# A decoder trunk on eight cores: two half-loads at the end change places, eighteen unread matmuls are added, and the weight stream is laid out by partition in DRAM

## The chip, the cores and the metric

The kernel runs on the 8 cores of one Trainium2 chip. Every core runs the same program on its own tokens and reads all the weights from its own copy in DRAM; the cores don't talk to each other. The metric is the device time of the slowest core, in microseconds, as the median over runs.

## The reference

One step of a conditioned decoder layer: a conditioning vector gives nine modulation rows, and three blocks follow, each on a normed and modulated `h`.

```python
mod = silu(c) @ w_ada + b_ada                       # 9 rows of 1024: shift, scale, gate x 3
x = x + 0.5 * gt1 * swiglu(rmsnorm(x, g_ffn1) * (1 + sc1) + sh1, w_ffn1_up, w_ffn1_down)
hm = rmsnorm(x, g_mix) * (1 + scm) + shm
a, g, p = split(hm @ w_in)                          # 512 columns each
v = silu(layernorm(causal_depthwise_conv(a * sigmoid(g), width=31)))
q = per_group_linear(trailing_means(p, windows=(2, 4, 8, 16)) - p) * pool_scale
x = x + gtm * (concat(v, q) @ w_out)
x = x + 0.5 * gt2 * swiglu(rmsnorm(x, g_ffn2) * (1 + sc2) + sh2, w_ffn2_up, w_ffn2_down)
y = rmsnorm(x, g_final)
```

D_MODEL is 1024, D_FF 2816, everything is float32. A core has 64 tokens of the prompt, 8 of its sample and a halo of 30, 102 rows in all (72 in the last block).

## The kernel before

All large weights are cut into 112 steps of 1 MiB (128 partitions x 2048 floats), and `STEPS` fixes their order: `ada` (a half of 512 columns of a modulation row's weights), `up` and `down` (a unit of 256 hidden columns has two up steps and one down step), `in` and `out` of the mixer. All engines walk through that list. SyncE loads step i into slot i % 9 of `w_raw` when PE has finished step i - 9 (`step_done`). In DRAM a step was a block of its own: `stream[i, p, :]`, with rows of 2048 floats and 64 floats of padding, so that its 128 rows stand 8448 bytes apart.

Precision comes from splitting. ScalarE rounds a step to `w_hi` (L623), VectorE makes the rest `w_lo` (L837), PE multiplies x_hi w_hi, x_lo w_hi, x_hi w_lo (L400, L403, L408). `ada` steps are not split: four matmuls of 32 rows in two passes each, eight records (L440). A whole unit of `ada` then goes through `cond_hi` on ScalarE (L706), `cond_rows` on VectorE (L854) and two matmuls that spread it over all tokens (`hand_out_mod`, L421 and L453), before ScalarE or VectorE takes it up into `mod`.

The last steps are `QUARTERED`: they are handled in quarters (c, k) of 512 columns each, L632 on ScalarE, L910 on VectorE, L490, L491 and L493 on PE. Before the change these are down 8, 9 and 10 of the second feed-forward block; down 8 is loaded whole (`LOADED_WHOLE`), the other two in four loads of 256 KiB. The second half (c = 1) of down 10 is multiplied unsplit (L498). When PE is done, VectorE and ScalarE make the residual, the final norm and the output.

`stay_awake` issues `row_everywhere` matmuls into `g_ps` whose result nobody reads (L421). `AWAKE_AT` says after which steps five of them stand. The mixer's stage holds the conversions `CONV_T_AT`, `POOL_T_AT` and `POOL_MIX_AT` on PE (L546, L556, L605) and the depthwise convolution on VectorE (L943, L950), with the `ada` steps of rows 6 and 7 between them.

Of the kernel before, what the change touches and what calls it, by code (L numbers as in the profile page):

```python
# [51 lines left out]
STEP_PITCH = STEP_N + 64  # L52
# [1125 lines left out]
```

## Time and profile before

| | us |
|---|---|
| median of 3 runs | 371.83 (371.82 to 373.73) |
| the profiled execution's own time | 373.78 |
| its span, slowest core (core 3) | 372.0 |
| spans of the 8 cores | 367.7 to 372.0 |
| PE busy / DVE busy / ACT busy on core 3 | 313.4 / 248.7 / 206.0 |

The span runs from the first to the last instruction of a core; the execution's own time holds 1.8 us more than the slowest span. Busy times of engines overlap. Matmuls are pipelined, so that a busy PE is not a PE at its peak.

### The profile page before, as it was taken

What the parts mean: (1) busy time and instruction counts of PE and PEld (TensorE: products, weight loads), DVE (VectorE), ACT (ScalarE), POOL (GpSimd) and SP (SyncE); (2) the same over time, 40 slices, a digit from 0 to 9 for tenths busy, and PEclk for the clock granted to TensorE, in tenths of its full rate; (3) what the DMA queues carried; (4) which work ended last, traced back from release to release, by engine and by line L of the source; (5) the groups of instructions that cost most, each with busy time, mean ns of one, the idle gap of its engine ahead of it and who ended that gap; (6) DMA issues with size and microseconds to landing.
All of it is one profiled execution on the core that took longest, in us unless ns stands there. A gap on an engine that the chain in (4) does not pass through costs nothing.

```text
span 372.0 us, 3726 instructions; the slowest of 8 cores (367.7 to 372.0 us)
## 1 busy us (share of the span) xinstructions
PE 313.4 (84%) x1389; PEld 173.4 (47%) x1389; DVE 248.7 (67%) x221; ACT 206.0 (55%) x234; POOL 2.1 (1%) x8
## 2 busy tenths in 40 slices
PE   0486649999999999764889788799899999999983
PEld 0011217666566666211546443465565555555541
DVE  1302436987787877312858894977879878888574
ACT  1053136677676666123477423593887666667464
POOL 0000000000000000000000000000000000000000
PEclk9999688999999999987899968979999999999998
DMA  7999999999999999999999999999999999999931
GB/s 193 318 331 336 334 344 332 343 341 334 342 343 330 349 327 349 344 340 339 344 330 347 345 335 337 339 342 337 341 336 341 338 344 342 341 332 337 312 125 32
DMA packets 18103, 119.44 MB, mean 321 GB/s; under 512 B 2199, under 2 KB 2455, under 8 KB 4006
## 3 DMA queue, kind: packets, MB, share of 16 engines
q1 hardware_dynamic: 17666, 118.62, 94.4%
q10 hardware_dynamic: 308, 0.36, 0.4%
q8 instruction: 11, 0.18, 0.2%
q0 software_dynamic: 112, 0.22, 0.2%
q14 instruction: 6, 0.05, 0.0%
HBM read 118.74 MB, written 0.52 MB: 321 GB/s over the span
## 4 chain that ended last, share of the span: by engine, by line
PE 41%; DMA 38%; DVE 11%; ACT 6%; issue 2%; SPq 1%; ACTq 0%; DVEq 0%
DMA w_raw<-stream 38%; PE main L408 11%; PE main L400 7%; PE main L403 7%; DVE w_lo L837 6%; ACT w_hi L623 5%; PE main L440 3%; PE acc L400 2%; PE acc L403 2%; PE acc L408 2%; DVE v L950 1%; DVE taps L943 1%; PE acc L493 1%; SPq L380 1%; DVE cond_rows L854 1%
## 5 line engine op out<-in xcount | busy, mean ns | idle before, releaser
L837 DVE TENSOR_TENSOR w_lo<-w_raw,w_hi 128x2048 fp32r<-128x2048 f32 x73 | 165.4, 2289 | 50.3 <-ACT w_hi L623 50.0
L623 ACT ACTIVATE w_hi<-w_raw 128x2048 fp32r<-128x2048 f32 x73 | 137.6, 1912 | 36.1 <-DMA w_raw<-stream 36.0
L400 PE MATMUL main<-w_hi,hm_hi 128*102 128x512 f32 (+1 forms) x200 | 80.2, 401 | 5.7 <-ACT w_hi L623 5.5
L403 PE MATMUL main<-w_hi,hm_lo 128*102 128x512 f32 (+1 forms) x200 | 79.5, 398 | 0.0
L440 PE MATMUL main<-w_raw,cond 128*32 128x512 f32 x288 | 47.5, 757 | 29.0 <-DMA w_raw<-stream 19.4
L408 PE MATMUL main<-w_lo,hm_hi 128*102 128x512 f32 (+1 forms) x200 | 57.2, 408 | 3.4 <-DVE w_lo L837 2.8
L400 PEld LDWEIGHTS main<-w_hi,hm_hi 128*102 128x102 f32 (+1 forms) x200 | 31.5, 157 | 23.9 <-issue 9.2
L408 PEld LDWEIGHTS main<-w_lo,hm_hi 128*102 128x102 f32 (+1 forms) x200 | 29.1, 158 | 27.7 <-DVE w_lo L837 16.8
L854 DVE SCALAR_TENSOR_TENSOR cond_rows<-main,con,cond_hi 128x512 fp32r<-128x512 f32 x18 | 13.5, 748 | 39.1 <-ACT cond_hi L706 39.1
L403 PEld LDWEIGHTS main<-w_hi,hm_lo 128*102 128x102 f32 (+1 forms) x200 | 31.6, 158 | 14.3
L440 PEld LDWEIGHTS main<-w_raw,cond 128*32 128x32 f32 x288 | 7.2, 121 | 49.2 <-DMA w_raw<-stream 23.7
L693 ACT ACTIVATE sil<-main 102x256 f32<-102x256 f32 (+1 forms) x22 | 8.4, 384 | 37.0 <-PE main L408 36.8
L400 PE MATMUL acc<-w_hi,hid_hi 128*102 128x512 f32 (+1 forms) x76 | 25.4, 417 | 4.0 <-ACT w_hi L623 4.0
L706 ACT ACTIVATE cond_hi<-main 128x512 fp32r<-128x512 f32 x18 | 10.6, 591 | 28.8 <-PE main L440 27.9
L403 PE MATMUL acc<-w_hi,hid_lo 128*102 128x512 f32 (+1 forms) x76 | 24.6, 405 | 0.0
L408 PE MATMUL acc<-w_lo,hid_hi 128*102 128x512 f32 (+1 forms) x76 | 21.2, 400 | 0.7 <-DVE w_lo L837 0.5
L716 ACT ACTIVATE mod<-main 102x512 f32<-102x512 f32 x12 | 7.1, 591 | 23.4 <-PE main L453 23.4
L421 PE MATMUL g_ps<-rows_split,onehot 128*102 128x512 f32 x51 | 15.5, 418 | 1.1 <-ACT g_rows L699 1.1
L408 PEld LDWEIGHTS acc<-w_lo,hid_hi 128*102 128x102 f32 (+1 forms) x76 | 11.6, 158 | 8.3 <-DVE w_lo L837 3.2
L403 PEld LDWEIGHTS acc<-w_hi,hid_lo 128*102 128x102 f32 (+1 forms) x76 | 12.3, 162 | 6.0
L400 PEld LDWEIGHTS acc<-w_hi,hid_hi 128*102 128x102 f32 (+1 forms) x76 | 11.0, 162 | 8.2 <-issue 4.9
L421 PEld LDWEIGHTS g_ps<-rows_split,onehot 128*102 128x102 f32 x51 | 8.1, 168 | 13.7 <-issue 7.4
(100 smaller groups left out, 229.2 us busy)
## 6 DMA issues: line engine op xcount, KB each, us to landing
w_raw<-stream SPq DMA_DIRECT2D x110, 1024.0 KB, 21.8
w_raw<-stream SPq DMA_DIRECT2D x8, 256.0 KB, 17.5
x<-x_in SPq DMA_DIRECT2D x1, 448.0 KB, 14.8
wp<-w_pool SPq DMA_DIRECT2D x1, 256.0 KB, 29.9
con<-consts SPq DMA_DIRECT2D x1, 210.0 KB, 9.9
y_out<-hm SPq DMA_DIRECT2D x1, 144.0 KB
y_out<-hm ACTq DMA_DIRECT2D x1, 144.0 KB
rows_raw<-row_vectors ACTq DMA_DIRECT2D x1, 128.0 KB, 9.7
```

What stands on the lines that cost most here:

```text
L380: sync.dma_start(w_raw[:, i % RAW_SLOTS], stream[i, :, 0:STEP_N]).then_inc(raw_ready[i % RAW_SLOTS], 16)
L400: nc.tensor.matmul(out[c], x_hi[kk], hi[:, kk, cols], start=start and kk == 0, stop=False)
L403: nc.tensor.matmul(out[c], x_lo[kk], hi[:, kk, cols], start=False, stop=False)
L408: ins = nc.tensor.matmul(out[c], x_hi[kk], lo[:, kk, cols], start=False, stop=stop and kk == k - 1)
L421: return nc.tensor.matmul(out[0:TOKENS], onehot[:, row:row + 1].broadcast_to([P, TOKENS]), rows_split[:], start=True, stop=stop)
L440: ins = nc.tensor.matmul(out[STRIP * k:STRIP * (k + 1)], cond[:, KH * h + k], w[:, k], start=h == 0, stop=h == 1)
L623: nc.scalar.activation(w_hi[:, n % HI_SLOTS], w_raw[:, i % RAW_SLOTS], ACT.Copy).then_inc(w_hi_ready, 1)
L693: nc.scalar.activation(sil[0:m, n % 2], tile_of(STEPS[i])[0:m, 0:HID], ACT.Silu).then_inc(sil_ready, 1)
L706: nc.scalar.activation(cond_hi[:], tile_of(STEPS[i]), ACT.Copy).then_inc(cond_rows_hi, 1)
L716: nc.scalar.activation(mod_row(s)[0:TOKENS, c * BANK:(c + 1) * BANK], tile_of(("ada", s, c, 0))[0:TOKENS], ACT.Copy, scale=1.0 if s in SHI ...
L837: nc.vector.tensor_tensor(w_lo[:, i % RAW_SLOTS], w_raw[:, i % RAW_SLOTS], w_hi[:, n % HI_SLOTS].bitcast(F32), ALU.subtract).then_inc(w_lo ...
L854: nc.vector.scalar_tensor_tensor(cond_rows[:, u % 2], tile_of(("ada", s, c, 0)), con[:, C_REST:C_REST + 1], cond_hi[:].bitcast(F32), ALU.mult,
```

## The change

Three things. The order of the end alternates: `ada 8,1,0`, down 9, `ada 8,1,1`, down 10, and down 8 becomes an ordinary split step; the last hand-out moves behind the first quarter of down 10. `stay_awake` comes at five more places of the mixer. And the stream's DRAM tensor is laid out by partition: all 112 rows of a partition stand behind each other, with 64 floats of tail, so that the 128 rows of one load stand (112 x 2048 + 64) x 4 = 917,760 bytes apart and the next load's row begins where this one's ends. The bytes that are loaded and the shapes of the loads in SBUF are the same.

```diff
-STEP_PITCH = STEP_N + 64
+ROW_TAIL = 64
...
             if j >= 2:
-                if f and j == FF_UNITS - 1:
-                    out.append(between[0])
                 out.append(("down", f, j - 2))
-        return out + between[f:] + [("down", f, FF_UNITS - 2), ("down", f, FF_UNITS - 1)]
+        tail = [("down", f, FF_UNITS - 2), ("down", f, FF_UNITS - 1)]
+        return out + ([between[0], tail[0], between[1], tail[1]] if f else between + tail)
...
-QUARTERED = tuple(("down", 1, FF_UNITS - n) for n in (3, 2, 1))
-LOADED_WHOLE = 1
+QUARTERED = (("down", 1, FF_UNITS - 2), ("down", 1, FF_UNITS - 1))
...
-AWAKE_AT = {AT["ada", 6, 1, 1]: 2 * COLS, AT["ada", 7, 0, 1]: 2 * COLS + 1, AT["ada", 7, 1, 1]: 3 * COLS}
+AWAKE_AT = {AT["ada", 6, 1, 1]: 2 * COLS, AT["ada", 7, 0, 0]: 2 * COLS + 1, AT["ada", 7, 0, 1]: 2 * COLS + 1,
+            AT["ada", 7, 1, 0]: 3 * COLS, AT["ada", 7, 1, 1]: 3 * COLS}
...
+            stream_row = stream[:, 0:N_STEPS * STEP_N].rearrange("p (i n) -> p i n", i=N_STEPS)
...
-                            sync.dma_start(to, stream[i, :, of]).then_inc(quarter_ready[n][2 * c + k], 16)
+                            sync.dma_start(to, stream_row[:, i, of]).then_inc(quarter_ready[n][2 * c + k], 16)
                 else:
-                    sync.dma_start(w_raw[:, i % RAW_SLOTS], stream[i, :, 0:STEP_N]).then_inc(raw_ready[i % RAW_SLOTS], 16)
+                    sync.dma_start(w_raw[:, i % RAW_SLOTS], stream_row[:, i]).then_inc(raw_ready[i % RAW_SLOTS], 16)
...
+                        if last and (c, k) == (0, 0):
+                            hand_out_mod(*LAST_UNIT)
...
-                if step in (("ada", 3, 0, 1), ("ada", 8, 1, 0)):
-                    turn_hidden(int(step[1] == 8), FF_UNITS - 1)
+                if step in (("ada", 3, 0, 1), ("down", 1, FF_UNITS - 3)):
+                    turn_hidden(int(kind == "down"), FF_UNITS - 1)
                 if i == CONV_T_AT:
+                    stay_awake(2 * COLS, 3)
...
                 if i == POOL_T_AT:
+                    stay_awake(2 * COLS, 3)
...
                 if i == POOL_MIX_AT:
+                    stay_awake(2 * COLS, 2)
...
-    out = np.zeros((N_STEPS, P, STEP_PITCH), np.float32)
+    out = np.zeros((P, N_STEPS * STEP_N + ROW_TAIL), np.float32)
...
-        out[i, :, 0:STEP_N] = rows_by_chunk(w).reshape(P, STEP_N)
+        out[:, i * STEP_N:(i + 1) * STEP_N] = rows_by_chunk(w).reshape(P, STEP_N)
```

PE, the end of the second feed-forward block before the change, from the transpose of hidden unit 9 on (the L440 rows are the two `ada` halves of row 8; L490, L491 and L493 are a quarter, of which four stand between the two L440 rows, and here the last is shown):

```order
L537 MATMUL turn<-con,hidden 128x72 x2
L440 MATMUL main<-w_raw,cond 32x512 x4
L537 MATMUL turn<-con,hidden 128x72 x2
...
L490 MATMUL acc<-w_hi,hid_hi 72x512
L491 MATMUL acc<-w_hi,hid_lo 72x512
L493 MATMUL acc<-w_lo,hid_hi 72x512
L440 MATMUL main<-w_raw,cond 32x512 x4
```

The same place of the change (L398, L401 and L406 are an ordinary split step, here down 8; L438 is `ada`, L488, L489 and L491 are a quarter):

```order
L537 MATMUL turn<-con,hidden 128x72 x2
L398 MATMUL acc<-w_hi,hid_hi 72x512 x2
L401 MATMUL acc<-w_hi,hid_lo 72x512 x2
L398 MATMUL acc<-w_hi,hid_hi 72x512 x2
L401 MATMUL acc<-w_hi,hid_lo 72x512 x2
L406 MATMUL acc<-w_lo,hid_hi 72x512 x4
L537 MATMUL turn<-con,hidden 128x72 x2
L438 MATMUL main<-w_raw,cond 32x512 x4
```

Down 8 now stands ahead of the last hidden unit's transpose and of the first `ada` half. Before, four quarters (down 9) stood between the second `ada` half and the hand-out (L421, L453), and two more behind it. After the change PE's last rows, from the second `ada` half on, are these:

```order
L438 MATMUL main<-w_raw,cond 32x512 x4
L488 MATMUL acc<-w_hi,hid_hi 72x512
L489 MATMUL acc<-w_hi,hid_lo 72x512
L491 MATMUL acc<-w_lo,hid_hi 72x512
L419 MATMUL main<-rows_split,onehot 102x512
L451 MATMUL main<-cond_rows,hand_out 102x512
L488 MATMUL acc<-w_hi,hid_hi 72x512
L489 MATMUL acc<-w_hi,hid_lo 72x512
L491 MATMUL acc<-w_lo,hid_hi 72x512
L496 MATMUL acc<-w_raw,hid_whole 72x512 x2
```

Only one quarter stands now between that half and the hand-out (L419, L451), and one more before the whole pair. SyncE's last loads of the change follow the same order:

```order
L378 DMA w_raw<-stream 128x2048 x100
L376 DMA w_raw<-stream 128x512 x4
L378 DMA w_raw<-stream 128x2048
L376 DMA w_raw<-stream 128x512 x4
L380 DMA y_out<-hm 72x512
```

Before, the eight loads of 128 x 512 stood together at the end. On PE in the mixer (`g_ps` rows are the unread matmuls), the change has this between the pooling transpose and row 7's second half:

```order
L419 MATMUL g_ps<-rows_split,onehot 102x512 x3
L556 MATMUL turn<-con,pool_tok 128x72 x4
L438 MATMUL main<-w_raw,cond 32x512 x4
L419 MATMUL g_ps<-rows_split,onehot 102x512 x2
L608 MATMUL turn<-pooled,wp 128x72 x4
L438 MATMUL main<-w_raw,cond 32x512 x12
```

Before, the two groups of `g_ps` rows in this piece were not there and the rest stood in the same order.

## Rows read from the trace of the kernel before

**Rows 1.** The page: granted clock, DMA share (tenths) and rate in 40 slices.

```profile
PEclk9999688999999999987899968979999999999998
DMA  7999999999999999999999999999999999999931
GB/s 193 318 331 336 334 344 332 343 341 334 342 343 330 349 327 349 344 340 339 344 330 347 345 335 337 339 342 337 341 336 341 338 344 342 341 332 337 312 125 32
```

**Rows 2.** Stretches of 50 us: core 0's, then two of core 3's.

```profile
core 0: us, PE busy (x) PEld busy (x) DVE busy (x) ACT busy (x) POOL busy (x), PEclk, DMA share, GB/s
100.00:150.00 50.00, 48.91 (x207) 31.74 (x206) 40.34 (x28) 32.31 (x28) 0.00 (x0) 1.00 1.00 344
...
0.00:50.00 50.00, 26.19 (x116) 5.73 (x116) 12.30 (x27) 12.95 (x24) 1.06 (x6) 0.93 0.95 306
...
200.00:250.00 50.00, 43.53 (x197) 23.84 (x196) 41.11 (x31) 26.46 (x39) 1.01 (x2) 0.83 1.00 338
```

**Rows 3.** The page: splits of whole steps, and the stream's loads.

```profile
L837 DVE TENSOR_TENSOR w_lo<-w_raw,w_hi 128x2048 fp32r<-128x2048 f32 x73 | 165.4, 2289 | 50.3 <-ACT w_hi L623 50.0
L623 ACT ACTIVATE w_hi<-w_raw 128x2048 fp32r<-128x2048 f32 x73 | 137.6, 1912 | 36.1 <-DMA w_raw<-stream 36.0
...
w_raw<-stream SPq DMA_DIRECT2D x110, 1024.0 KB, 21.8
w_raw<-stream SPq DMA_DIRECT2D x8, 256.0 KB, 17.5
```

**Rows 4.** Short stretches near core 3's end, columns as in rows 2.

```profile
350.00:353.00 3.00, 3.00 (x20) 1.44 (x18) 0.78 (x3) 0.56 (x2) 0.00 (x0) 1.00 0.98 292
...
357.00:359.00 2.00, 2.00 (x13) 0.61 (x12) 1.09 (x2) 0.26 (x1) 0.00 (x0) 1.00 0.14 55
```

**Rows 5.** The chain that ended last, core 3: start, us, what.

```profile
326.17 0.47 PE acc L400 x2
...
334.87 0.46 PE acc L400 x2
```

**Rows 6.** Waits, 285 to 352 us: first of core 0, then of core 3.

```profile
ACT w_hi L623 <- DMA w_raw<-stream: 17.5, 15, 2.4
...
ACT sil L693 <- PE main L408: 19.1, 7, 2.8
```

**Rows 7.** Spans and mean granted clock of the cores.

```profile
core 0: 370.8 us, clock 0.950
...
core 3: 372.0 us, clock 0.942
```

**Rows 8.** Timeline and one stretch of core 3 in the mixer: start, us, instruction.

```profile
216.09 1.74 PE L556 MATMUL turn<-con,pool_tok 117*128 117x72 f32 x8 [0.69 <-ACT pool_tok L780]
217.76 1.94 PE L440 MATMUL main<-w_raw,cond 128*32 128x512 f32 x8
...
226.75 1.40 PE L421 MATMUL g_ps<-rows_split,onehot 128*102 128x512 f32 x5
...
229.77 0.75 DVE L854 SCALAR_TENSOR_TENSOR cond_rows<-main,con,cond_hi 128x512 fp32r<-128x512 f32 x1 [4.48 <-ACT cond_hi L706]
...
217.00:226.00 9.00, 9.00 (x44) 3.61 (x43) 8.07 (x7) 2.41 (x7) 0.00 (x0) 0.50 1.00 337
```

**Rows 9.** Timeline of core 3 from the last up step to PE's end.

```profile
351.02 1.09 PE L408 MATMUL main<-w_lo,hm_hi 128*72 128x512 f32 x4
...
354.38 3.70 DVE L910 TENSOR_TENSOR w_lo<-w_raw,w_hi 128x512 fp32r<-128x512 f32 x6
...
354.50 0.43 PE L490 MATMUL acc<-w_hi,hid_hi 128*72 128x512 f32 x1 [0.99 <-ACT w_hi L632]
...
357.61 1.06 PE L440 MATMUL main<-w_raw,cond 128*32 128x512 f32 x8
...
358.74 0.60 ACT L706 ACTIVATE cond_hi<-main 128x512 fp32r<-128x512 f32 x1 [1.79 <-PE main L440]
...
359.37 0.75 DVE L854 SCALAR_TENSOR_TENSOR cond_rows<-main,con,cond_hi 128x512 fp32r<-128x512 f32 x1 [1.28 <-ACT cond_hi L706]
...
363.62 1.88 PE L498 MATMUL acc<-w_raw,hid_whole 128*72 128x512 f32 x4
```

More of the change, by code:

```diff
@@ L105 @@
 LAST_OF_FFN1, LAST_OF_MIXER = AT["down", 0, FF_UNITS - 1], AT["out", len(OUT_PAIRS) - 1]
+LAST_UNIT = (N_MOD - 1, COLS - 1)
 LATE_UNITS = ((5, 0), (6, 0), (6, 1), (7, 0), (7, 1), (8, 0))
 HANDED_OUT = {i + (2 if step[1:3] in LATE_UNITS else 1): step[1:3]
-              for i, step in enumerate(STEPS) if step[0] == "ada" and step[3] == 1}
+              for i, step in enumerate(STEPS) if step[0] == "ada" and step[3] == 1 and step[1:3] != LAST_UNIT}
 ROWS_LO_AT = {i + (step[1:3] == (6, 0)): step[1:3] for i, step in enumerate(STEPS) if step[0] == "ada" and step[3] == 1}
-TAKEN_UP = {i + is_split(i): unit for i, unit in HANDED_OUT.items() if unit != (N_MOD - 1, COLS - 1)}
+TAKEN_UP = {i + is_split(i): unit for i, unit in HANDED_OUT.items()}
 SPLIT_STEPS = [i for i in range(N_STEPS) if is_split(i)]
@@ L623, in split_hi, with hi_quarter @@
                 nc.scalar.activation(w_hi[:, n % HI_SLOTS], w_raw[:, i % RAW_SLOTS], ACT.Copy).then_inc(w_hi_ready, 1)
-            def hi_quarters(n, halves=range(COLS)):
-                act.wait_ge(step_done, SPLIT_STEPS[len(SPLIT_STEPS) + n - HI_SLOTS] + 1)
-                for c in halves:
-                    for k in range(2):
-                        if quarter_split(n, c):
-                            act.wait_ge(*quarter_landed(n, c, k))
-                            nc.scalar.activation(quarter_of_hi(n, c, k), quarter(n, c, k)[0],
-                                                 ACT.Copy).then_inc(quarter_hi, 1)
+            def hi_quarter(n, c, k):
+                if (c, k) == (0, 0):
+                    act.wait_ge(step_done, SPLIT_STEPS[len(SPLIT_STEPS) + n - HI_SLOTS] + 1)
+                act.wait_ge(*quarter_landed(n, c, k))
+                nc.scalar.activation(quarter_of_hi(n, c, k), quarter(n, c, k)[0], ACT.Copy).then_inc(quarter_hi, 1)
             steps_split = [0]
@@ L736, in _ @@
                         root(0)
-                    if h == 1 and (s, c) != (N_MOD - 1, COLS - 1):
+                    if h == 1 and (s, c) != LAST_UNIT:
                         hi_cond_rows(i, s, c)
@@ L752, in _ @@
                         hi_hidden(step[1], step[2] - 1)
-                if step in (("ada", 3, 0, 1), ("ada", 8, 1, 0)):
-                    hi_hidden(int(step[1] == 8), FF_UNITS - 1)
-                if step in (QUARTERED[0], QUARTERED[2]):
-                    hi_quarters(QUARTERED.index(step))
-                if step == QUARTERED[1]:
-                    hi_quarters(1, [0])
-                    hi_cond_rows(i - 1, N_MOD - 1, COLS - 1)
-                    hi_quarters(1, [1])
-                if step == QUARTERED[2]:
-                    copy_mod(N_MOD - 1, COLS - 1)
+                if step in (("ada", 3, 0, 1), ("down", 1, FF_UNITS - 3)):
+                    hi_hidden(int(kind == "down"), FF_UNITS - 1)
+                if step == QUARTERED[0]:
+                    for c in range(COLS):
+                        hi_quarter(0, c, 0)
+                        hi_quarter(0, c, 1)
+                if step == QUARTERED[1]:
+                    hi_quarter(1, 0, 0)
+                    hi_cond_rows(i - 1, *LAST_UNIT)
+                    hi_quarter(1, 0, 1)
+                    copy_mod(*LAST_UNIT)
                 if step == ("down", 0, FF_UNITS - 1):
@@ L899, in lo_hidden, with lo_quarter @@
                                         ALU.subtract).then_inc(turn_lo, 1)
[L901 to L911 removed]
+            def lo_quarter(n, c, k):
+                w, lo, _ = quarter(n, c, k)
+                dve.wait_ge(quarter_hi, 4 * n + 2 * c + k + 1)
+                nc.vector.tensor_tensor(lo, w, quarter_of_hi(n, c, k).bitcast(F32), ALU.subtract).then_inc(quarter_lo, 1)
             def up_times_gate(i, f, j):
@@ L987, in _ @@
                         lo_hidden(step[1], step[2] - 1)
-                if step in (("ada", 3, 0, 1), ("ada", 8, 1, 0)):
-                    lo_hidden(int(step[1] == 8), FF_UNITS - 1)
-                if step == ("ada", 8, 1, 0):
+                if step in (("ada", 3, 0, 1), ("down", 1, FF_UNITS - 3)):
+                    lo_hidden(int(kind == "down"), FF_UNITS - 1)
+                if step == ("down", 1, FF_UNITS - 3):
                     nc.vector.tensor_copy(hid_whole[:], turned(T_HID[1] + FF_UNITS - 1, 2, KEPT)).then_inc(
                         hid_whole_ready, 1)
-                if step in (QUARTERED[0], QUARTERED[2]):
-                    lo_quarters(QUARTERED.index(step))
+                if step == QUARTERED[0]:
+                    for c in range(COLS):
+                        lo_quarter(0, c, 0)
+                        lo_quarter(0, c, 1)
                 if step == QUARTERED[1]:
-                    lo_quarters(1, [0])
-                    lo_cond_rows(N_MOD - 1, COLS - 1)
-                    lo_quarters(1, [1])
+                    lo_quarter(1, 0, 0)
+                    lo_cond_rows(*LAST_UNIT)
+                    lo_quarter(1, 0, 1)
                 if step == ("down", 0, FF_UNITS - 1):
```

19 lines of the change are left out of this document (3 added, 16 removed).

## The prediction, made before the change was run

> **What bounds the kernel now.** I read the page first. Its digit rows say that the 16 DMA engines are busy nine tenths or more in every slice from the second to the 38th, and that they move 318 to 349 GB/s in slices 2 to 37, of which 2 is the lowest [rows 1]. The same table by long stretches gives the DMA share as 1.00 and the rate as 338 and 344 GB/s, whether PE is busy 43.5 us of 50 (core 3, 200 to 250 us) or 48.9 (core 0, 100 to 150 us) [rows 2]. So the weights' stream sets the pace: 110 loads of 1 MiB and eight of 256 KiB, 112 MiB or 117.4 MB [rows 3]. At 340 GB/s that is 345 us; the first 50 us at 306 GB/s [rows 2] and 1.3 MB of other transfers make some 355 us of it, and the DMA share falls to 0.14 between 357 and 359 us [rows 4]. One per cent of rate is therefore worth about 3.5 us of time, which is more than anything else in this change can be worth.
>
> The second question is how far the arithmetic hangs behind the stream. In the second feed-forward block a unit is three loads. The chain shows the same matmuls of two successive units at 326.17 and 334.87 us, so a unit of arithmetic takes 8.70 us [rows 5]; three loads of 1.049 MB at 340 GB/s take 9.25 us. Arithmetic is 6% faster than data there, so a backlog shrinks by 0.55 us per unit. On core 0 ScalarE waits 17.5 us for the stream in that block: it has caught up. On core 3 it waits for PE alone, and no row names the stream: that core never catches up, and it is the slowest (372.0 us against 370.8) [rows 6, 7]. It got its backlog in the mixer. There eight records of L440 take 1.94 us at 217.76, and they take 1.06 us at 357.61 [rows 8, 9]: from 217 to 226 us the granted clock is 0.50, the lower level of 1.2 GHz [rows 8], after a stretch in which PE had waited for the pooling tokens and for DVE. DVE then waits 4.48 us for the modulation row (L854 at 229.77) before it may go on with the convolution [rows 8].
>
> The last stretch is a chain of its own. From the end of the last up step (352.1 us on core 3) PE runs to 365.5 us, 13.4 us: two ada half-units of 1.06, ten split quarters of about 0.69 (three matmuls of 0.23 each), the hand-out of two matmuls, 0.47, the whole pair of 1.88, some transposes, and some 1.5 us of waits. After PE's end 6.4 us follow (two residual halves, the norm, the store), which the change doesn't touch [rows 9].
>
> **The change part by part.** My sum is made against the profiled execution: span 372.0, time 373.78, so 1.8 us lie outside the span [rows 7]. The median of the runs shown is 371.83, some 2 us shorter than the profiled one; the forecast is the median plus the differences.
>
> *1, the order of the end.* The order of loads becomes up, down 8, ada, down 9 in quarters, ada, down 10 in quarters. PE's matmuls are the same in number. What moves: down 8 is split whole on ACT (1.91 us) and DVE (2.29 us) [rows 3], ahead of time like every other step, instead of in four quarters (on DVE six of them take 3.70, 0.62 each, and the first cannot start before the hidden units are turned) [rows 9]. PE goes from the last up step straight into it, so that the waits before and in the first quarters (0.99 for L632 [rows 9], the transposes' 0.8 in front of it in part) disappear: a gain of 1.1 to 1.5 us. Against this, the last ada half now lands later and its chain is bare: L440's end, cond_hi 0.60, cond_rows 0.75, hand-out 0.47, with only one quarter (0.69) to fill it, where four quarters (2.8 us) covered it before. I walk it from 352.1: transpose 0.3, down 8 2.8, transpose 0.3, ada 1.06, four quarters at DVE's pace to 359.8, ada to 360.8, cond_hi to 361.5, cond_rows to 362.3, hand-out to 362.8, last quarter to 363.3, whole pair to 365.2. So PE ends at 365.2 instead of 365.5. On a core that has caught up, the last load has to land first: four quarter loads (0.77 us each at 340 GB/s) lie behind that ada half, so that its chain and the whole pair end about 3 us after the last landing; core 3's PE stood some 6 us behind the stream's end. **Minus 0.3 us**, with bounds of minus 1.5 (all waits gone, nothing new bare) and plus 1.5 (the ada chain fully bare). The wait that DVE puts on top is counted in: lo of down 8 comes ahead of `hidden` of the last unit.
>
> *2, the unread matmuls.* Eighteen more rows_split matmuls into g_ps, which nobody reads. Five of them take 1.40 us at the upper clock, about 0.25 each and a tail [rows 8], so together 4.4 us, and 7.7 at the lower. Eight stand where PE waits anyhow: three (0.72 us) before L546 and three before L556, where it waits 0.69 us for the tokens [rows 8], and two before the pooled map, where it waits for ACT too. The ten others stand between two ada halves of the same unit, in a stretch where PE of core 3 is idle 6.5 us of 50 [rows 2]. In return the clock should stay at its upper level there: the eight records at 217.76 lose 0.9 us, and the 24 behind them in the same state up to three times that, and most of DVE's wait of 4.48 hangs on them. For core 3 that is 2 to 3 us less backlog, and since that core stands some 1.2 us behind core 0 at the end, it is worth at most those 1.2 us: then core 0, at the data's pace, is the slowest. Without the cover ten matmuls cost 2.4 us of backlog, most of which the 6% of surplus takes back before the end. **Minus 0.4 us**, between minus 1.2 and plus 1.0.
>
> *3, the place of the rows.* Packets stay as they are: 128 rows of 8 KiB per load, the same queue and the same number of issues. Only the addresses change: a load's rows stood 8448 bytes apart, in one stretch of 1.03 MiB, and now they stand 917,760 bytes apart, with the next load's row right behind each. No row of this trace has such a load, so the cost is bounded by the rates that occur: from the lowest slice of the steady part, 327 GB/s (minus 3.8%, plus 13.7 us), to the highest, 349 (plus 2.6%, minus 9 us), and 292 GB/s in a stretch of 3 us near the end as an outer mark [rows 1, 4]. The nearest row is the steady rate itself. It is the same within 2% in stretches in which the slot releases and the loads beside it differ. I take **0**, since nothing in the packets changes, and keep both ends.
>
> A rule speaks against this part. This trace has a pitch of 8448 bytes at 338 and 344 GB/s, and no larger pitch [rows 2]. The Trainium skill, DMA: Bandwidth & Descriptors, section Latency and other measured facts, tells of copies of 128 rows that fall from 214 GB/s to 207 at a row pitch of 512 KiB and further at larger powers of two, where a pad of 192 bytes did not help and one of 4 KiB did. 917,760 is 7 x 131,072 + 256, a pad of the useless kind on a multiple of 128 KiB. By its 3.3% at 512 KiB the estimate would be plus 11.7 us, 383 us; by the trace's steady rate the sum stays at 371. No run here shows the large pitch yet.
>
> Sum: 371.8 - 0.3 - 0.4 + 0 = **371.1 us**.
>
> **The rivals.** A: slower, since the rows of one load lie far apart. Sixteen DMA engines, and sixteen more of the neighbour core, now read from as many distant places at once, each moving by 896 KiB from row to row, where they walked together through one MiB. Every visit to such a place brings 8 KiB and no more. For it speaks that the rate is the one thing without slack, so that any loss is passed on in full; against it that each row is still 8 KiB long. At 333 GB/s (2% less) it gives +7 us, 378; at the 327 of the lowest slice 384. It decides from a loss of 0.7% (338 GB/s), which takes back parts 1 and 2 and 1.9 us more. The rule above is this mechanism with a larger price.
>
> B: faster, since the places are spread. If the engines of one load now stand in each other's way, because the whole load lies in one MiB, spreading helps. At 345 GB/s it gives minus 5 us, 366. The page's best slices (349 twice) show that more than 340 can be had for 9 us [rows 1]. The arithmetic caps it: at 8.70 us per unit [rows 5] it takes a rate of 361, so that the floor is about 360.
>
> C: parts 1 and 2 do nothing, or cost 1 us, and the layout nothing: 371.8 to 373. It ends within the same half per cent as my forecast.
>
> **How the numbers follow.** What a measurement of this kernel can tell from no change is about 0.5%, 1.9 us. Unchanged rate, with A and B outside (my forecast with C): 0.38. A: 0.35, of which a third is over 3%. B: 0.27. From these: faster 0.27, same 0.38, slower 0.35. The range reaches into both rivals: low 363 (rate up by 2.4%), high 383 (rate down by 3.4%), with about 0.05 below and 0.12 above. The likeliest case by itself has 369.5 to 373.
>
> **What would show it.** The GB/s of the 50 us stretches from 50 to 345 us: 338 to 344 again for the forecast, under 337 on all cores for A, over 344 for B. Part 2: no 1.2 GHz stretch between 205 and 235 us on any core, L440 at about 0.13 us per record there, and rows of waits for the stream on core 3's ScalarE in the second block. Part 1: PE without a gap after the last up step, an idle place of 1 us or more before the last L453's group, and PE's end 13.1 us after the last up step. The prediction is wrong if the rate moves by over 0.7%, or if the unread matmuls sit on the path of the mixer and starve the slots so that the DMA share falls below 0.98.

## The result and the profile after

The changed kernel takes **373.57 us** (median of 16 runs, 372.66 to 374.79) against 372.14 (371.19 to 373.73, 16 runs) for the kernel before on the same chip. The ratio is **1.0031, 95% interval 1.0017 to 1.0046**: slower by 0.3%, 1.2 us. The forecast was 0.7 us faster, 371.1. The change of time lies inside the half per cent that I had called no difference; 16 runs of each kernel resolve it all the same. The profiled execution took 372.94 us with a span of 371.1 on its slowest core, 3.

The page after, in the same digit rows as [rows 1], and its loads as in [rows 3]:

```profile
PEclk9997869888989888995899999999999999999998
DMA  7999999999999999999999999999999999999951
GB/s 187 322 336 321 337 343 333 351 341 321 337 336 340 332 345 340 337 347 332 331 327 344 342 346 319 351 337 339 341 336 336 328 345 343 349 339 331 336 182 32
...
w_raw<-stream SPq DMA_DIRECT2D x110, 1024.0 KB, 21.5
w_raw<-stream SPq DMA_DIRECT2D x8, 256.0 KB, 20.9
```

Long and short stretches of core 3, columns as in [rows 2]:

```profile
217.00:226.00 9.00, 8.01 (x59) 3.79 (x62) 8.34 (x7) 2.48 (x8) 0.18 (x1) 1.00 0.99 337
357.00:359.00 2.00, 2.00 (x13) 1.08 (x15) 1.21 (x3) 0.24 (x1) 0.00 (x0) 1.00 0.41 160
...
100.00:150.00 50.00, 50.00 (x204) 36.51 (x203) 39.85 (x28) 32.79 (x28) 0.00 (x0) 0.85 1.00 338
200.00:250.00 50.00, 43.41 (x227) 24.49 (x226) 41.34 (x31) 26.72 (x39) 1.01 (x2) 1.00 1.00 339
300.00:345.00 45.00, 44.44 (x195) 25.83 (x194) 37.29 (x26) 31.31 (x26) 0.00 (x0) 1.00 1.00 341
```

The stream still sets the pace: its share is 1.00 in the three long stretches shown, at 338 to 341 GB/s, where [rows 2] have 338 and 344. Nothing in these rates stands out: over all cores and all stretches of some 50 us from 50 to 345 us they are 334 to 342, before 334 to 344. The mean from 50 to 345 us is 338 GB/s; the experiments below show what it is without the new layout. From 217 to 226 us the granted clock of core 3 is 1.00, where [rows 8] had 0.50. From 100 to 150 us it is 0.85 while PE is busy without a break, and the same table shows 1.00 on core 0 before [rows 2]. That did not move the data: the 61st load lands at 200.3 us (mean of the cores), before at 200.4. All 16 executions of the changed kernel have such a lower clock, 0.91 to 0.92 as a mean over span and cores, where the experiments e1 to e5 have 0.95. Whether that is part of its 1.2 us is not shown: the executions of the kernel before that stand beside it have no clocks on record, and its profiled one has 0.94 to 0.97. Between 357 and 359 us the DMA share is 0.41, before 0.14 [rows 4]: the data end later.

The waits from 285 to 352 us of core 3 and of core 0, columns as in [rows 6]:

```profile
ACT sil L693 <- PE main L406: 13.0, 8, 2.7
DVE w_lo L838 <- ACT w_hi L626: 12.9, 13, 1.8
ACT w_hi L626 <- DMA w_raw<-stream: 8.7, 11, 1.5
```

```profile
ACT sil L693 <- PE main L406: 18.6, 8, 2.7
...
ACT w_hi L626 <- DMA w_raw<-stream: 2.7, 3, 1.3
```

In [rows 6] core 3 never waited for the stream and core 0 did for 17.5 us. Now core 3 waits 8.7 us and core 0 only 2.7. In this execution the core that lagged has been helped, and a core that had caught up has lost its slack. The spans have drawn together [rows 7]:

```profile
core 0: 370.7 us, clock 0.931
core 1: 368.8 us, clock 0.940
...
core 3: 371.1 us, clock 0.916
```

The chain that ended last on core 3 (start, us, what) now goes through the stream:

```profile
315.57 0.46 PE acc L398 x2
...
324.26 0.47 PE acc L398 x2
...
338.88 20.54 DMA w_raw<-stream
359.50 0.64 ACT w_hi L633
360.20 0.57 issue
360.77 0.76 DVE cond_rows L855
361.57 0.48 PE main L419
362.98 1.73 PE acc L496 x4
```

A unit of arithmetic is 8.69 us, as before (8.70). But the last long piece ahead of the end is a load that lands at 359.4 us. What follows it, the first quarter of down 10, the conditioning row and the hand-out, is the part that the new order left bare.

Core 3 from the last up step to PE's end, start and us first, in answer to [rows 9]:

```profile
350.30 1.14 PE L406 MATMUL main<-w_lo,hm_hi 128*72 128x512 f32 x4 [0.17 <-DVE w_lo L838]
...
352.79 0.61 PE L401 MATMUL acc<-w_hi,hid_lo 128*72 128x512 f32 x2
353.55 1.15 PE L406 MATMUL acc<-w_lo,hid_hi 128*72 128x512 f32 x4
...
355.71 2.50 DVE L906 TENSOR_TENSOR w_lo<-w_raw,w_hi 128x512 fp32r<-128x512 f32 x4
...
358.91 0.16 PEld L438 LDWEIGHTS main<-w_raw,cond 128*32 128x32 f32 x8 [0.41 <-DMA w_raw<-stream]
358.91 1.06 PE L438 MATMUL main<-w_raw,cond 128*32 128x512 f32 x8
359.50 0.63 ACT L633 ACTIVATE w_hi<-w_raw 128x512 fp32r<-128x512 f32 x1 [2.27 <-DMA w_raw<-stream]
360.04 0.60 ACT L706 ACTIVATE cond_hi<-main 128x512 fp32r<-128x512 f32 x1
...
360.27 0.43 PE L488 MATMUL acc<-w_hi,hid_hi 128*72 128x512 f32 x1 [0.30 <-ACT w_hi L633]
...
361.57 0.48 PE L419 MATMUL main<-rows_split,onehot 128*102 128x512 f32 x1 [0.21 <-DVE cond_rows L855]
...
362.81 1.88 PE L496 MATMUL acc<-w_raw,hid_whole 128*72 128x512 f32 x4
```

The last up step ends at 351.4 and PE at 364.7, 13.2 us, against 13.4 before. As means over the cores these distances are 12.9 and 13.6 us.

### The profile page after: what moved, and what is told of

Read it like the earlier page. It is cut to its first block, busy times and chain, and to the rows that moved or that the text cites. A ratio compares the mean times of both kernels' runs of the same rounds, so it can differ in the third digit from the quotient of the medians.

```text
span 371.1 us, 3755 instructions; the slowest of 8 cores (368.8 to 371.1 us)
## 1 busy us (share of the span) xinstructions
PE 316.9 (85%) x1407; PEld 180.2 (49%) x1407; DVE 248.9 (67%) x218; ACT 206.4 (56%) x231; POOL 2.3 (1%) x8
## 4 chain that ended last, share of the span: by engine, by line
PE 47%; DMA 31%; DVE 9%; ACT 7%; issue 3%; SPq 1%; ACTq 0%
DMA w_raw<-stream 31%; PE main L406 12%; PE main L398 10%; PE main L401 10%; DVE w_lo L838 5%; ACT w_hi L626 4%; PE acc L406 4%; PE acc L398 4%; PE acc L401 3%; PE g_ps L419 1%; DVE taps L938 1%; PE main L438 1%; ACT L647 1%; PE turn L537 1%; DVE v L945 1%
## 5 line engine op out<-in xcount | busy, mean ns | idle before, releaser
L838 DVE TENSOR_TENSOR w_lo<-w_raw,w_hi 128x2048 fp32r<-128x2048 f32 x74 | 167.9, 2290 | 51.9 <-ACT w_hi L626 51.7
L626 ACT ACTIVATE w_hi<-w_raw 128x2048 fp32r<-128x2048 f32 x74 | 140.4, 1914 | 39.1 <-DMA w_raw<-stream 38.9
L398 PE MATMUL main<-w_hi,hm_hi 128*102 128x512 f32 (+1 forms) x200 | 82.0, 410 | 4.6 <-ACT w_hi L626 4.6
L401 PE MATMUL main<-w_hi,hm_lo 128*102 128x512 f32 (+1 forms) x200 | 81.6, 408 | 0.0
L438 PE MATMUL main<-w_raw,cond 128*32 128x512 f32 x288 | 45.9, 728 | 28.0 <-DMA w_raw<-stream 18.2
L406 PE MATMUL main<-w_lo,hm_hi 128*102 128x512 f32 (+1 forms) x200 | 57.9, 413 | 2.9 <-DVE w_lo L838 2.6
L398 PEld LDWEIGHTS main<-w_hi,hm_hi 128*102 128x102 f32 (+1 forms) x200 | 32.7, 164 | 23.6 <-issue 8.8
L406 PEld LDWEIGHTS main<-w_lo,hm_hi 128*102 128x102 f32 (+1 forms) x200 | 31.3, 164 | 24.1 <-DVE w_lo L838 11.6
L401 PEld LDWEIGHTS main<-w_hi,hm_lo 128*102 128x102 f32 (+1 forms) x200 | 32.8, 164 | 14.7
L855 DVE SCALAR_TENSOR_TENSOR cond_rows<-main,con,cond_hi 128x512 fp32r<-128x512 f32 x18 | 13.5, 748 | 36.0 <-ACT cond_hi L706 36.0
L398 PE MATMUL acc<-w_hi,hid_hi 128*102 128x512 f32 (+1 forms) x80 | 28.0, 435 | 2.7 <-ACT w_hi L626 2.7
L438 PEld LDWEIGHTS main<-w_raw,cond 128*32 128x32 f32 x288 | 6.7, 117 | 46.3 <-DMA w_raw<-stream 24.2
L401 PE MATMUL acc<-w_hi,hid_lo 128*102 128x512 f32 (+1 forms) x80 | 27.0, 421 | 0.0
L406 PE MATMUL acc<-w_lo,hid_hi 128*102 128x512 f32 (+1 forms) x80 | 23.5, 420 | 0.1
L419 PE MATMUL g_ps<-rows_split,onehot 128*102 128x512 f32 x69 | 20.7, 415 | 2.4 <-ACT g_rows L699 2.4
L419 PEld LDWEIGHTS g_ps<-rows_split,onehot 128*102 128x102 f32 x69 | 10.9, 167 | 17.1 <-issue 10.0
L406 PEld LDWEIGHTS acc<-w_lo,hid_hi 128*102 128x102 f32 (+1 forms) x80 | 13.5, 171 | 7.1 <-DVE w_lo L838 0.9
L401 PEld LDWEIGHTS acc<-w_hi,hid_lo 128*102 128x102 f32 (+1 forms) x80 | 13.7, 172 | 6.5
L398 PEld LDWEIGHTS acc<-w_hi,hid_hi 128*102 128x102 f32 (+1 forms) x80 | 12.4, 174 | 8.0 <-issue 4.4
```

The lines of the kernel that those rows point to most:

```text
L398: nc.tensor.matmul(out[c], x_hi[kk], hi[:, kk, cols], start=start and kk == 0, stop=False)
L401: nc.tensor.matmul(out[c], x_lo[kk], hi[:, kk, cols], start=False, stop=False)
L406: ins = nc.tensor.matmul(out[c], x_hi[kk], lo[:, kk, cols], start=False, stop=stop and kk == k - 1)
L419: return nc.tensor.matmul(out[0:TOKENS], onehot[:, row:row + 1].broadcast_to([P, TOKENS]), rows_split[:], start=True, stop=stop)
L438: ins = nc.tensor.matmul(out[STRIP * k:STRIP * (k + 1)], cond[:, KH * h + k], w[:, k], start=h == 0, stop=h == 1)
L626: nc.scalar.activation(w_hi[:, n % HI_SLOTS], w_raw[:, i % RAW_SLOTS], ACT.Copy).then_inc(w_hi_ready, 1)
```

## Experiments

Each ratio is to the kernel before on the same chip, with its 95% interval. "Cores' mean" is the mean over the 8 cores of the span, less the same mean of the kernel before beside it; it moves less than the slowest core.

### The three parts by themselves

`e1` puts the new layout alone into the kernel before, `e2` is the change with the old layout, `e3` the alternating end alone, `e4` the 18 unread matmuls alone. The edits are the lines of the change's diff, by part.

> The kernel before with the new place of the rows alone (128 rows of a load 917,760 bytes apart); order of the end and unread matmuls as before. Theory 1, the rows' place costs the time (each DMA engine visits a new far place for every 8 KiB row): ratio 1.003 to 1.006, and fewer DMA packets run at their shortest time. Theory 2, the end and the unread matmuls cost it: ratio 1.000 within 0.0015.

> The changed kernel with the stream laid out by step again, rows of a load 8448 bytes apart. Theory 1 (the rows' place): ratio 0.995 to 1.000, the forecast's small gain of 0.7 us. Theory 2 (the end or the unread matmuls): ratio 1.003 again, with a granted clock or a backlog in the mixer that is no better than before.

> Only the alternating end, by-step layout, unread matmuls as before. By the forecast's sum minus 0.3 us, ratio 0.999, and PE's end 13.1 us after its last up step where it was 13.4. If the bare ada chain costs more than the waits that go, ratio 1.001 to 1.004 and a larger distance. Theory 1 expects no loss here.

> Only the eighteen unread matmuls in the mixer, everything else as before. By the forecast minus 0.4 us, ratio 0.999, with the granted clock at its upper level from 205 to 235 us. If they stand on the mixer's path, ratio 1.001 to 1.004, and the second feed-forward block begins later and keeps that delay to the end. Theory 1 expects no loss here.

| | ratio | cores' mean, us |
|---|---|---|
| e1, layout | 1.0033 [1.0017, 1.0049] | +1.3 |
| e2, end and unread | 1.0019 [1.0001, 1.0038] | +0.8 |
| e3, end | 0.9990 [0.9975, 1.0005] | -0.3 |
| e4, unread | 1.0040 [1.0024, 1.0055] | +1.3 |

Only the end moves as forecast, by an amount whose interval holds no change. The unread matmuls, forecast at minus 0.4 us, cost 0.4%, and the layout, forecast at nothing, 0.3%. The three single results add up to +0.6%, twice what the whole change costs.

### The unread matmuls, eight and ten

`e5` has only the eight that stand ahead of the transposes and of the pooled map; `e6` only the ten, five between the two `ada` halves of unit 14 and five between those of unit 15.

```diff
                 if i == CONV_T_AT:
+                    stay_awake(2 * COLS, 3)
                 if i == POOL_T_AT:
+                    stay_awake(2 * COLS, 3)
                 if i == POOL_MIX_AT:
+                    stay_awake(2 * COLS, 2)
```

```diff
-AWAKE_AT = {AT["ada", 6, 1, 1]: 2 * COLS, AT["ada", 7, 0, 1]: 2 * COLS + 1, AT["ada", 7, 1, 1]: 3 * COLS}
+AWAKE_AT = {AT["ada", 6, 1, 1]: 2 * COLS, AT["ada", 7, 0, 0]: 2 * COLS + 1, AT["ada", 7, 0, 1]: 2 * COLS + 1,
+            AT["ada", 7, 1, 0]: 3 * COLS, AT["ada", 7, 1, 1]: 3 * COLS}
```

> The kernel before with only the eight unread matmuls that stand ahead of the three transposes and maps (3, 3 and 2). Theory U, the ten between two ada halves are the loss: here the modulation row of unit 13 comes 1.5 us earlier, nothing behind it later, the second block begins about 1 us earlier, ratio 0.996 to 1.000. Rival, any added matmul delays the mixer: ratio 1.001 to 1.003.

> The kernel before with only the ten unread matmuls that stand between two ada halves of units (7,0) and (7,1). Theory U: the cond_rows of these two units come 1.2 and 2.4 us later, and so do the convolution's last sum and the first up step; ratio 1.003 to 1.007, all of the loss of the eighteen and more. Rival, the loss is spread over all eighteen: ratio 1.001 to 1.003.

The eight: 0.9984 [0.9960, 1.0007], cores' mean -0.3 us. The ten: **1.0092 [1.0065, 1.0118]**, +2.5 us. The ten cost more than the 1.003 to 1.007 expected of them. The place can be read on VectorE of core 0, where each unit's conditioning row is made (units 13, 14 and 15). The kernel before:

```profile
226.85 0.75 DVE L854 SCALAR_TENSOR_TENSOR cond_rows<-main,con,cond_hi 128x512 fp32r<-128x512 f32 x1 [1.55 <-ACT cond_hi L706]
232.37 0.74 DVE L854 SCALAR_TENSOR_TENSOR cond_rows<-main,con,cond_hi 128x512 fp32r<-128x512 f32 x1
237.22 0.74 DVE L854 SCALAR_TENSOR_TENSOR cond_rows<-main,con,cond_hi 128x512 fp32r<-128x512 f32 x1
```

With the eight:

```profile
226.01 0.75 DVE L857 SCALAR_TENSOR_TENSOR cond_rows<-main,con,cond_hi 128x512 fp32r<-128x512 f32 x1 [1.55 <-ACT cond_hi L709]
231.52 0.75 DVE L857 SCALAR_TENSOR_TENSOR cond_rows<-main,con,cond_hi 128x512 fp32r<-128x512 f32 x1
235.66 0.74 DVE L857 SCALAR_TENSOR_TENSOR cond_rows<-main,con,cond_hi 128x512 fp32r<-128x512 f32 x1
```

With the ten, and two of the groups of five on PE:

```profile
226.69 0.75 DVE L855 SCALAR_TENSOR_TENSOR cond_rows<-main,con,cond_hi 128x512 fp32r<-128x512 f32 x1 [3.07 <-ACT cond_hi L707]
235.64 0.75 DVE L855 SCALAR_TENSOR_TENSOR cond_rows<-main,con,cond_hi 128x512 fp32r<-128x512 f32 x1 [3.36 <-ACT cond_hi L707]
240.98 0.74 DVE L855 SCALAR_TENSOR_TENSOR cond_rows<-main,con,cond_hi 128x512 fp32r<-128x512 f32 x1
```

```profile
228.70 2.20 PE L422 MATMUL g_ps<-rows_split,onehot 128*102 128x512 f32 x5 [1.95 <-ACT g_rows L700]
...
236.14 1.40 PE L422 MATMUL g_ps<-rows_split,onehot 128*102 128x512 f32 x5 [0.44 <-ACT g_rows L700]
```

The row of unit 14 comes 3.3 us later than before and VectorE waits 3.36 us for it. The five matmuls are only part of that. `stay_awake` waits until ScalarE has copied the last gains out of `g_ps`, and at the new place that copy is not done: PE stands 1.95 us. A matmul that nobody reads has a wait of its own, and all real work behind it in PE's queue waits too.

Not all of this wait is new. The kernel before had one for the same copy behind the next `ada` half, and it had some room at the second of the two places. First a row of core 3, then one of core 0:

```profile
231.79 1.41 PE L421 MATMUL g_ps<-rows_split,onehot 128*102 128x512 f32 x5 [1.09 <-ACT g_rows L699]
```

```profile
233.70 1.06 PE L440 MATMUL main<-w_raw,cond 128*32 128x512 f32 x8 [1.73 <-DMA w_raw<-stream]
```

The first wait is 0.5 to 1.1 us over the cores, so that the 1.95 us hold some 0.9 to 1.4 of new standing. Between the halves of unit 14, PE had an idle place on two cores (0.3 and 0.4 us) and none over 0.15 us on six; between those of unit 15 it had 0 to 1.7 us, 0.7 on the mean.

The changed kernel has the same waits (PE, then VectorE, core 3):

```profile
217.49 1.06 PE L438 MATMUL main<-w_raw,cond 128*32 128x512 f32 x8
...
228.95 1.41 PE L419 MATMUL g_ps<-rows_split,onehot 128*102 128x512 f32 x5 [1.95 <-ACT g_rows L699]
...
234.82 1.40 PE L419 MATMUL g_ps<-rows_split,onehot 128*102 128x512 f32 x5 [0.44 <-ACT g_rows L699]
```

```profile
226.93 0.75 DVE L855 SCALAR_TENSOR_TENSOR cond_rows<-main,con,cond_hi 128x512 fp32r<-128x512 f32 x1 [1.55 <-ACT cond_hi L706]
234.31 0.75 DVE L855 SCALAR_TENSOR_TENSOR cond_rows<-main,con,cond_hi 128x512 fp32r<-128x512 f32 x1 [1.79 <-ACT cond_hi L706]
```

The eight L438 at 217.49 take 1.06 us instead of 1.94 and unit 13 comes at 226.93 instead of 229.77 [rows 8]: the gain of the clock is there. It is gone one unit later.

On other cores the ten bring a clock loss of their own. Core 0 of the change, PE, and a stretch with columns as in [rows 2]:

```profile
227.76 1.89 PE L419 MATMUL g_ps<-rows_split,onehot 128*102 128x512 f32 x5 [1.95 <-ACT g_rows L699]
229.58 1.94 PE L438 MATMUL main<-w_raw,cond 128*32 128x512 f32 x8
...
228.50:231.50 3.00, 3.00 (x12) 0.55 (x10) 2.84 (x3) 0.00 (x0) 0.00 (x0) 0.50 0.99 344
```

PE stands 1.95 us, and 0.6 us after that the granted clock falls to 0.50, the lower level of 1.2 GHz, for some 3.5 us. These rows take 1.89 and 1.94 us where core 3 takes 1.41 and 1.06. That happens on five of the eight cores of the change, on five in e4, four in e2 and six in e6; the same wait passes without it on the others. It is also why the first group in the rows of e6 above takes 2.20 us and the second 1.40. One can count the cores that have a stretch at 0.50 between 205 and 235 us, in one execution of each run. Without any of the eighteen they are 3 to 6 of 8, at 214 to 227 us (3 before, 5 in e1, 4 in e3). With the eight but not the ten they are none in e5, e12 and e18 and one in e17. So the eight do remove the old low stretch, whichever cores it falls on, and the ten put a new one behind it.

As means over the cores, in us:

| | unit 13 | unit 14 | unit 15 | first up step, block 2 | last up step ends |
|---|---|---|---|---|---|
| before | 227.1 | 232.6 | 236.9 | 259.9 | 349.8 |
| e5, the eight | 225.6 | 231.1 | 235.3 | 258.2 | 348.6 |
| e6, the ten | 227.2 | 235.8 | 241.1 | 263.5 | 352.2 |
| e4, all 18 | 225.3 | 233.6 | 239.0 | 261.4 | 350.0 |
| the change | 225.9 | 234.2 | 239.6 | 262.0 | 350.9 |

The kernel before was profiled in an execution of 373.78 us, 2 us above its median, so its row is late by itself. From e5 to e4 the ten are added: 3.2 us at the first up step, of which the block takes back 1.8, and 1.4 are left at its end. That is the loss of e4. e6 ends later still, since it has the ten's losses without the eight's gain. How the 3.2 us divide into the matmuls, the longer wait and the clock is not shown by a run of its own.

### The layout: how far, or to which address

If rows far apart cost time because they are far apart, the tail behind a row must not matter. `e7` has no tail (pitch 917,504 bytes), `e8` one of 4 KiB (921,600); both are e1 otherwise.

```diff
-ROW_TAIL = 64
+ROW_TAIL = 0       # e7; 1024 in e8
```

> The layout by partition alone, without the tail: rows of a load 917,504 bytes apart, seven times 128 KiB exactly. If equal low address bits of the rows are what costs, it is slower than with the tail (over 1.005, and packets longer); if the distance alone is, ratio 1.003 like with the tail.

> The layout by partition alone with a tail of 4096 bytes: rows 921,600 bytes apart. If the tail of 256 bytes left the rows on the same places of the memory and 4 KiB part them, ratio 1.000 and the packets' durations as with the by-step layout; if the distance alone costs, ratio 1.003.

e7: 1.0001 [0.9974, 1.0027]; e8: 0.9983 [0.9959, 1.0007]; the intervals overlap. Equal address bits should have made e7 the worst, over 1.005 and with longer packets, and it is not: its cores' mean is +0.5 us against +1.3 in e1. So e1 was run again (`e9`), with blocks of four steps (`e10`, rows 33,024 bytes apart) and a pitch of exactly 1 MiB (`e11`) beside it, then `e13` (e1 once more) beside `e14` (e8 once more), with 1 MiB + 256 bytes (`e15`) and 1 MiB + 4 KiB (`e16`).

```diff
-STEP_PITCH = STEP_N + 64
+NEAR = 4                                             # e10
+ROW_PITCH = NEAR * STEP_N + 64
...
-                    sync.dma_start(w_raw[:, i % RAW_SLOTS], stream[i, :, 0:STEP_N]).then_inc(raw_ready[i % RAW_SLOTS], 16)
+                    sync.dma_start(w_raw[:, i % RAW_SLOTS], stream[i // NEAR, :, (i % NEAR) * STEP_N:(i % NEAR + 1) * STEP_N]).then_inc(raw_ready[i % RAW_SLOTS], 16)
...
```

```diff
-ROW_TAIL = 64
+ROW_TAIL = 16 * STEP_N             # e11; + 64 in e15, + 1024 in e16
```

> The layout by partition alone with its tail of 256 bytes (pitch 917,760), once more, to stand on one chip beside the two that follow. Theory 1: 1.003 again, and the mean over the cores 1.3 us above that of before. Rival, the first measurement was that chip's: 1.000.

> Blocks of four steps: four successive rows of a partition behind each other, the 128 rows of one load 33,024 bytes apart (4 x 8192 + 256). If what costs is that a row's neighbours in memory belong to other loads, ratio 1.003 and about half of the packets at their shortest time; if it is the far distance, ratio 1.000 and two thirds of them.

> The layout by partition with a tail of 128 KiB, so that the rows of a load stand exactly 1 MiB apart. If it is equal address bits that cost, this is the worst pitch so far: ratio 1.02 or more and longer packets. If only the spread over places costs, ratio 1.003.

> Layout by partition alone with its tail of 256 bytes, on one chip with the next three. Theory 1b (address bits of the rows): ratio 1.002 to 1.004, cores on average 1.2 us above before. Rival (distance alone): the same as the tail of 4 KiB beside it.

> Layout by partition alone with a tail of 4096 bytes. Theory 1b: ratio 0.998 to 1.000, at least 0.6 us less than the tail of 256 bytes on the average of the cores. Rival (distance alone): no difference from it.

> Rows of a load 1 MiB + 256 bytes apart (pitch 1 MiB took 511 us). Theory 1b with the skill's figure, that a pad of 192 bytes does not help: still over 450 us. Rival, any pad parts the rows: 373 to 380 us.

> Rows of a load 1 MiB + 4 KiB apart. Theory 1b: the loss of the 1 MiB pitch is gone, 371 to 376 us, since 128 rows spread over 512 KiB of low addresses. Rival, the distance counts: at least as slow as the tail of 256 bytes on 896 KiB, 374 us and more.

| rows of a load apart, bytes | ratio | cores' mean, us |
|---|---|---|
| 33,024 (e10) | 0.9967 [0.9940, 0.9994] | -0.4 |
| 917,504 (e7) | 1.0001 [0.9974, 1.0027] | +0.5 |
| 917,760 (e1, e9, e13) | 1.0033, 1.0009 [0.9980, 1.0038], 1.0037 [1.0022, 1.0052] | +1.3, +1.2, +1.5 |
| 921,600 (e8, e14) | 0.9983, 1.0004 [0.9990, 1.0018] | +0.3, +0.6 |
| 1,048,576 (e11) | **1.3694** [1.3643, 1.3745] | +139 |
| 1,048,832 (e15) | **1.3566** [1.3536, 1.3597] | +132 |
| 1,052,672 (e16) | 1.0018 [1.0001, 1.0035] | +0.8 |

Core 5 of e11 and core 0 of e16, from 100 to 150 us, columns as in [rows 2]:

```profile
100.00:150.00 50.00, 37.82 (x143) 22.85 (x144) 27.75 (x18) 23.17 (x19) 0.00 (x0) 0.97 1.00 237
```

```profile
100.00:150.00 50.00, 48.15 (x201) 31.10 (x202) 40.13 (x28) 32.20 (x27) 0.00 (x0) 1.00 0.98 339
```

The two differ by 4 KiB in a pitch of a mebibyte, and by 102 GB/s. The DMA engines are as busy in the one as in the other, so the time is inside the packets: an 8 KiB packet takes 530 ns on the mean in e11, 534 in e15, 384 in e16. So the address bits of the pitch decide over the loss at 1 MiB, since the distance is all but the same in the three.

The loss of 0.3% at 917,760 bytes is another matter, and the runs show two things about it. First, the mean rate from 50 to 345 us is 340 to 341 GB/s in e2 to e6 and e12 with rows 8448 bytes apart, and 340 in e10 and e18 with 33,024. It is 338 to 339 in every run with rows 896 KiB and more apart whose stream is not collapsed: e1, e7, e8, e9, e13, e14, e16, e17 and the change. This half of a per cent comes with the large distance, whatever the tail. In the runs with no tail or one of 4 KiB (e7, e8, e14, e16) the cores' mean is 0.3 to 0.8 us above that of before.

Second, the tail of 256 bytes costs more than that, +1.2 to +1.5 us in e1, e9 and e13, and its packets are longer: 386.4 to 386.9 ns on the mean, against 383 in e7, e8 and e14, and 382 to 383 in e2 to e6. Side by side on one chip, e13 has 386.8 ns and 373.53 us, and e14 383.3 ns and 372.44 us: the 4 KiB tail gives over half of the loss back. But no tail at all gives back as much (e7, +0.5 us), although its rows stand on exact multiples of 128 KiB. So the account by equal address bits, which holds at 1 MiB, is not shown here, and why 256 bytes are the worst of the three stays open.

Of the 8 KiB packets, 65% take at most 312 ns with the old layout (309 is the commonest time), 51% in e1, e13 and the change, 52% in e7, 54% in e8 and e14, 58% in e10. The profiled execution of the kernel before, which was a late one, has 385 ns and 339 GB/s, between the two groups. So one execution alone does not tell them apart; the groups rest on eight and nine, one of each run.

### Both together

`e12` is the alternating end and the eight on the old layout, `e17` the change without the ten, `e18` the same as e12 on blocks of four.

```diff
-AWAKE_AT = {AT["ada", 6, 1, 1]: 2 * COLS, AT["ada", 7, 0, 0]: 2 * COLS + 1, AT["ada", 7, 0, 1]: 2 * COLS + 1,
-            AT["ada", 7, 1, 0]: 3 * COLS, AT["ada", 7, 1, 1]: 3 * COLS}
+AWAKE_AT = {AT["ada", 6, 1, 1]: 2 * COLS, AT["ada", 7, 0, 1]: 2 * COLS + 1, AT["ada", 7, 1, 1]: 3 * COLS}
```

> By-step layout, the alternating end and the first eight unread matmuls, without the ten others: what the single runs point to. From e3 (0.999) and e5 (0.998): ratio 0.994 to 0.998, first up step of the second block at 258 us.

> The changed kernel without the ten unread matmuls between two ada halves; the layout by partition stays. If the layout's data are late by themselves, removing the ten gives less than it did by step: ratio 0.999 to 1.002. If losses add up, 0.997 to 0.999 (1.0031 less the 0.4 to 0.9 per cent of the ten).

> Alternating end, the eight unread matmuls and blocks of four steps (rows of a load 33,024 bytes apart). From 0.9971 (end and eight) and 0.9967 (blocks of four): 0.993 to 0.997; if both only take back the same lateness, 0.997.

| | ratio | median, us | first up step, block 2 | last landing, us | last up step ends |
|---|---|---|---|---|---|
| e12 | 0.9971 [0.9949, 0.9992] | 372.04 | 258.5 | 358.1 | 348.3 |
| e17 | 1.0024 [1.0003, 1.0045] | 373.15 | 259.5 | 359.5 | 349.7 |
| e18 | 0.9977 [0.9956, 0.9999] | 371.21 | 258.0 | 358.7 | 348.1 |
| e4 | 1.0040 | 373.53 | 261.4 | 358.3 | 350.0 |
| e1 | 1.0033 | 373.79 | 259.9 | 360.0 | 349.7 |
| the change | 1.0031 | 373.57 | 262.0 | 359.9 | 350.9 |

The last three columns are means over the cores. In e4 the arithmetic enters the second block late and the data end early; in e1 it is the other way about; in the change both are late, and it costs no more than either. That fits an end that waits for whichever of the two comes last, and so does e17, which gains next to nothing from leaving out the ten, as its data are still late. I read this from the rows and from the sums. No run moves one of the two in small steps, the runs compared stand on different chips, and e17 and the change ran at a lower granted clock from 50 to 150 us (0.87 to 0.97 and 0.81 to 0.93 over the cores, against 0.95 to 0.98 in e1 to e4), so it is not shown. e12 and e18 beat the kernel before by 0.2 to 0.3%; which of them is the better was not told apart, since they ran on different chips.

## Why the prediction was wrong

**What bounds the kernel**: right. The stream sets the pace, and where the DMA rate fell by 30% (e11) the time rose by 37%. That core 3 was the late one is a matter of the execution: the low stretch in the mixer fell on cores 2, 3 and 4 in the one that I read, and on cores 0, 1, 5 and 6 in e3.

**Part 1, the order of the end, minus 0.3 us**: the size is right as far as can be told, -0.3 in the cores' mean of e3, whose interval holds 1.0. PE's end is 13.2 us after the last up step on core 3 of the change, forecast 13.1. In e3, the end alone, it is 13.5 on the mean of the cores against 13.6 before, so that the working behind the size is not confirmed: there the distance hardly moved, and -0.3 may be luck. I had looked for an idle place of 1 us before the last hand-out. The rows show 0.21 there and 0.30 before the quarter ahead of it; the ada half itself began only at 358.91, when its data had landed (the weight load of TensorE, PEld, stood 0.41 us for the stream). PE runs through down 8 nearly without a gap: 0.15 us from 353.40 to 353.55, for `w_lo`.

**Part 2, the unread matmuls, minus 0.4 us**: this step failed. It costs 0.4%, +1.3 us in e4. The half of it on the clock held for the eight: no stretch at 1.2 GHz from 205 to 235 us on any core of e5, and on core 3 of the change 1.06 us for eight records, and 8.7 us of waits for the stream. It did not hold for all eighteen. I had asked for no such stretch on any core, and the change has one on five of eight, right behind the wait that the ten bring along.

The half on the ten failed in its cover. I had counted PE's 6.5 idle us in 50 as room for them, an average over a stretch. At the first of the two places where they stand six of eight cores had no idle time, at the second there was 0.7 us on the mean, for groups of some 1.3 us each. The next `ada` half, the conditioning row and VectorE's convolution hang on them. I also priced them at 2.4 us if bare, and left out their wait for the gains' copy (1.95 us in place of at most 1.1, and 0.44) and the clock that fell behind it; measured are 3.2 us. And I had most of it taken back by the 6% of surplus, where 1.8 of 3.2 were.

**Part 3, the layout, 0 us**: this step failed too: the layout alone costs 0.33, 0.09 and 0.37% (e1, e9, e13), 1.2 to 1.5 us in the cores' mean. My ground was that nothing in the packets changes. Their bytes don't, but their duration does. My test for it, under 337 GB/s in the 50 us stretches of all cores, was too coarse: 334 to 342 stand there, before 334 to 344. The mean from 50 to 345 us over the cores shows it, 338 GB/s against 340 in e2, the same kernel on the old layout; that is the loss of 0.7% from which I had said that rival A decides.

The rule that I had weighed was the Trainium skill, DMA: Bandwidth & Descriptors, section Latency and other measured facts: 128-row copies slow down at row pitches of large powers of two, 192 bytes of pad do not help and 4 KiB do. At 1 MiB the runs agree in kind: with 256 bytes of tail the time stays at 505 us and with 4 KiB it is 373. At seven times 128 KiB they agree only in part: 4 KiB give over half of the loss back, but so does no pad at all. In size my estimate from it, plus 11.7 us, was nearly ten times too large there. It was taken from the figure at 512 KiB, and the runs show 917,504 bytes, seven times 128 KiB, as a mild case (1.0001).

Rival A had the right sign, and the rate agrees with its ground, the distance, for the part of 0.3 to 0.8 us; the rest goes with the tail of 256 bytes, which it does not name. Its price of 7 us was some six times too large. Rival C, 371.8 to 373, named the arithmetic part of it. Rival B, faster by spreading, is excluded at this pitch; in e10, at 33,024 bytes, a gain of 0.3% is seen with an interval that ends at 0.9994, once. B's floor of 360 does not follow from its own numbers: 361 GB/s are 6% more than 340, and at 3.5 us for one per cent that is some 350.

## What to carry to other kernels

Idle time of an engine over 50 us is no room for work at one place in it. Ask what hangs on the next real instruction behind, and what the filler itself waits for. A filler that waits can itself bring on the low clock that it is there to prevent. When a layout changes only where rows lie, test the pitch modulo large powers of two and a tail of 4 KiB, and also the distance. Read the duration of the packets and the rate over the whole steady part and all cores, since a rate per stretch of 50 us hides half a per cent. Delays of the data and of the arithmetic did not add here.

## What the runs showed of the hardware

- A pitch of exactly 1 MiB between the 128 rows of each load takes the stream from 339 to 237 GB/s with all eight cores streaming. 256 bytes more change little (505.3 against 511.6 us), 4 KiB more undo it (373.3). I had expected a loss of 2% or more.
- Rows 33,024 bytes apart were no worse than rows 8448 bytes apart, though only 58% of the packets took at most 312 ns there and 65% here. And e15 and e13 have 50 and 51% of such packets at 505 and 374 us. So that share by itself does not set the time.
- With rows 896 KiB to 1 MiB apart and no collapse, the stream runs at 338 to 339 GB/s from 50 to 345 us, with rows near each other at 340 to 341.
- After PE had stood 1.95 us, its granted clock fell to 0.50 on five of eight cores of the change, and not on the other three.
